# Taps of a gated convolution moved behind the next iteration's products, and a rotary table built inside another convolution's jobs

## The edit

VectorE's `branch_a` is split into `a_front` (the two products) and `a_back` (three taps and the last product). In iterations 4 to 7 of both layers and 1 to 3 of layer 1, the order becomes front of `it`, back of `it - 1`; in layer 0 the back of iterations 0 and 1 comes behind the normalization of the last block. The front waits for `y` of two iterations earlier in place of one. The rotary build is cut into `rope_op(0)` to `rope_op(6)`: 0 stays between iterations 3 and 4, 1 follows iteration 6's front and the back of 5, and 2 to 6 follow the taps of the convolution's jobs 0 to 4 in layer 0. ScalarE's sine moves from between its iterations 5 and 6 into job 6, and `raw` of job 4 waits for `rope_op(3)`.

```diff
@@ scalar: conv @@
+                    if l == 0 and n == 4:
+                        on.wait_ge(*rope_dve.at("f"))
                     act.activation(out=raw[:, 3 + p * 1024:3 + (p + 1) * 1024], in_=src,
                                    func=AF.Copy).then_inc(*cv_act.did(l, n, "raw"))
...
                     if n >= 2:
                         gate_z(l, n - 2)
+                    if l == 0 and n == 6:
+                        on.wait_ge(*rope_dve.at())
+                        act.activation(out=rope[0:64, :], in_=RP["d"][0:64, :], func=AF.Sin).then_inc(*rope_act.did())
...
@@ vector @@
-            def branch_a(l, its):
...
+            def a_front(l, it):
+                u, b = MA["u"], it % 2
+                t_sz, t_h, t_g, t_v = [MA["t%d_%d" % (i, b)] for i in range(4)]
+                o = 2 + it % 4 * 512
+                if it % 4 == 0:
+                    if it == 4:
+                        on.wait_ge(*a_dve.at(l, 2, "y"))
+                    dve.memset(u[:, 0:2], 0.0).then_inc(*a_dve.did(l, it, "u0"))
+                if it >= 2:
+                    on.wait_ge(*a_dve.at(l, it - 2, "y"))
+                on.wait_ge(*pA.at(l, it, 2))
+                on.wait_ge(*a_act.at(l, it, "h"))
+                dve.tensor_tensor(out=u[:, o:o + 512], in0=ps[bankA(it, 2)][:, :], in1=t_h,
+                                  op=ALU.mult).then_inc(*a_dve.did(l, it, "u"))
+                dve.tensor_tensor(out=t_g, in0=ps[bankA(it, 1)][:, :], in1=t_sz, op=ALU.mult).then_inc(*a_dve.did(l, it, "g"))
+
+            def a_back(l, it):
...
+                on.wait_ge(*a_dve.at(l, it, "u"))
+                dve.tensor_scalar(out=t_v, in0=u[:, o:o + 512], scalar1=VC(l, V_CA + j * 3 + 2), scalar2=None,
+                                  op0=ALU.mult).then_inc(*a_dve.did(l, it, "v2"))
+                for k in (1, 0):
+                    on.wait_ge(*a_dve.at(l, it, "v%d" % (k + 1)))
+                    dve.scalar_tensor_tensor(out=t_v, in0=u[:, o - 2 + k:o + 510 + k], scalar=VC(l, V_CA + j * 3 + k),
+                                             in1=t_v, op0=ALU.mult, op1=ALU.add).then_inc(*a_dve.did(l, it, "v%d" % k))
+                on.wait_ge(*a_dve.at(l, it, "v0"))
+                on.wait_ge(*a_dve.at(l, it, "g"))
+                dve.tensor_tensor(out=YT(j, tb * 512, 512), in0=t_v, in1=t_g, op=ALU.mult).then_inc(*a_dve.did(l, it, "y"))
...
@@ vector: conv, behind the taps of job n @@
+                    if l == 0 and n < 5:
+                        rope_op(n + 2)
...
@@ vector: order @@
             norm(0, 1)
-            branch_a(0, [0])
+            a_front(0, 0)
             norm(0, 2)
             for l in range(L):
-                branch_a(l, [0 if l else 1])
+                a_front(l, 0 if l else 1)
                 norm(l, 3)
-                branch_a(l, range(1 if l else 2, 4))
+                for it in range(1 if l else 2, 4):
+                    if l == 0:
+                        a_back(l, it - 2)
+                    a_front(l, it)
+                    if l > 0:
+                        a_back(l, it - 1)
                 if l == 0:
-                    rope_build()
+                    a_back(l, 2)
+                if l == 0:
+                    rope_op(0)
...
-                branch_a(l, range(4, 8))
+                for it in range(4, 8):
+                    a_front(l, it)
+                    a_back(l, it - 1)
+                    if l == 0 and it == 6:
+                        rope_op(1)
+                a_back(l, 7)
                 conv(l)
```

More of the change, by code:

```diff
@@ L981, in scalar @@
                 branch_a(l, range(0 if l else 2, 6))
-                if l == 0:
-                    on.wait_ge(*rope_dve.at())
-                    act.activation(out=rope[0:64, :], in_=RP["d"][0:64, :], func=AF.Sin).then_inc(*rope_act.did())
                 branch_a(l, range(6, 8))
@@ new lines, in a_back @@
+            def a_back(l, it):
+                j, tb, b = it // 4, it % 4, it % 2
+                u, t_g, t_v = MA["u"], MA["t2_%d" % b], MA["t3_%d" % b]
+                o = 2 + tb * 512
+                on.wait_ge(*a_dve.at(l, it, "u"))
[8 more added lines that the diff above has]
+                dve.tensor_tensor(out=YT(j, tb * 512, 512), in0=t_v, in1=t_g, op=ALU.mult).then_inc(*a_dve.did(l, it, "y"))
@@ L1141, in ssd, with rope_op @@
                         decayed(l, c + 1)
-            def rope_build():
+            def rope_op(n):
                 d, q = RP["d"][0:64, :], RP["i"][0:64, :].bitcast(I32)
                 rr = rope[0:64, :]
[L1146 to L1161, removed]
@@ new lines, in rope_op @@
+                if n == 0:
+                    on.wait_ge(*load_pos.at())
+                    dve.tensor_scalar(out=d, in0=d, scalar1=cf[0:64, 512:513], scalar2=cf[0:64, 513:514], op0=ALU.mult,
+                                      op1=ALU.add).then_inc(*rope_dve.did("a"))
+                if n == 1:
+                    on.wait_ge(*rope_dve.at("a"))
+                    dve.tensor_scalar(out=rr, in0=d, scalar1=1.0 / TWO_PI, scalar2=None, op0=ALU.mult).then_inc(*rope_dve.did("t"))
+                if n == 2:
+                    on.wait_ge(*rope_dve.at("t"))
+                    dve.tensor_copy(out=q, in_=rr).then_inc(*rope_dve.did("i"))
@@ new lines, in rope_op @@
+                if n == 3:
+                    on.wait_ge(*rope_dve.at("i"))
+                    dve.tensor_copy(out=rr, in_=q).then_inc(*rope_dve.did("f"))
+                if n == 4:
+                    on.wait_ge(*rope_dve.at("f"))
+                    dve.scalar_tensor_tensor(out=d, in0=rr, scalar=-TWO_PI, in1=d, op0=ALU.mult, op1=ALU.add).then_inc(*rope_dve.did("r"))
+                if n == 5:
+                    on.wait_ge(*rope_dve.at("r"))
+                    dve.tensor_scalar(out=rr, in0=d, scalar1=math.pi, scalar2=-TWO_PI, op0=ALU.is_gt,
+                                      op1=ALU.mult).then_inc(*rope_dve.did("w"))
@@ L1163, in lora @@
+                if n == 6:
+                    on.wait_ge(*rope_dve.at("w"))
+                    dve.tensor_tensor(out=d, in0=d, in1=rr, op=ALU.add).then_inc(*rope_dve.did())
             def lora(l):
```

## What the kernel has to compute

```python
def short_conv_branch(a_h, a_b, a_c, a_z, conv_w):            # branch A
    return a_b * causal_depthwise_conv(a_c * a_h, conv_w) * jax.nn.silu(a_z)
...
def ssd_branch(s_z, s_x, s_b, s_c, s_dt, conv_w, ...):         # branch B
    xbc = jnp.concatenate([s_x, s_b, s_c], axis=-1)
    xbc = jax.nn.silu(causal_depthwise_conv(xbc, conv_w) + conv_b)
    ...
def hybrid_layer(x, cos, sin, ...):
    h = rmsnorm(x, norm_g)
    proj = jnp.einsum('bsd,dc->bsc', h, w_in)
    ...
    y = jnp.concatenate([y_a, y_b, y_c], axis=-1)
    return x + jnp.einsum('bsm,md->bsd', y, w_out)
...
    ang = positions.astype(jnp.float32)[..., None] * inv_freq
    cos, sin = jnp.cos(ang), jnp.sin(ang)                      # rotary table, used in branch C
```

## The kernel as it stood

| | |
|---|---|
| time, median of 3 runs | 945.41 us (943.39 to 1017.1) |
| profiled execution: time, span | 944.71 us, 943.1 us |
| TensorE / VectorE / ScalarE busy | 85% / 59% / 63% |
| chain that ended last: TensorE / ScalarE / issue / VectorE | 64% / 14% / 9% / 8% |
| layer 0: last normalization; iterations 4 to 7 on TensorE | 62.34 us; 74 to 103 us |
| layer 0: rotary operations; sine on ScalarE | 76.19 to 87.6 us; 1.90 us at 90.15 us |
| layer 0: wait of ScalarE for TensorE ahead of `raw` of job 7 | 1.31 us |

### Its profile

One profiled execution on the slowest core, in us unless ns is written; L12 is line 12 of the kernel. 1 busy time (PEld: TensorE's weight loads), 2 busy tenths in 40 slices (PEclk: granted clock), 3 DMA queues, 4 the chain that ended last, 5 costly groups with the idle time before them and its releaser, 6 DMA issues.

```text
span 943.1 us, 17700 instructions; the slowest of 8 cores (936.9 to 943.1 us)
## 1 busy us (share of the span) xinstructions
PE 800.6 (85%) x5878; PEld 440.9 (47%) x5968; DVE 553.8 (59%) x864; ACT 598.2 (63%) x1086; POOL 196.1 (21%) x226
## 2 busy tenths in 40 slices
PE   1789978998965699999999997999797579998995
PEld 0235444443544456664445444554354446565442
DVE  0489655856287355644657466585547735654476
ACT  2562366765489999993432046666559999998332
POOL 1010000027797300001000000003869820000000
PEclk9999989999989799999999999999997989999998
DMA  7983202020000294007870220220000049300045
GB/s 168 273 119 56 34 1 40 12 45 1 1 1 1 31 259 161 1 3 151 214 157 1 35 33 1 40 34 23 1 1 2 2 95 241 115 2 2 0 179 179
DMA packets 46209, 63.98 MB, mean 68 GB/s; under 512 B 5318, under 2 KB 25338, under 8 KB 46042
## 3 DMA queue, kind: packets, MB, share of 16 engines
q1 hardware_dynamic: 25034, 43.52, 14.6%
q0 software_dynamic: 20224, 18.99, 14.2%
q10 hardware_dynamic: 864, 0.35, 0.2%
HBM read 64.74 MB, written 17.45 MB: 87 GB/s over the span
## 4 chain that ended last, share of the span: by engine, by line
PE 64%; ACT 14%; issue 9%; DVE 8%; DMA 3%; POOL 1%; ACTq 0%; DVEq 0%; POOLq 0%
PE psa L388 20%; PE psa L747 11%; PE psa L682 8%; PE psa L642 5%; PE psa L702 4%; PE psa L504 4%; DMA ring<-w_in 3%; ACT yT_sb L875 2%; PE psa L407 2%; ACT xT_sb L908 2%; ACT xn_sb L870 2%; PE psa L396 2%; PE psa L665 2%; DVE scr_sb L1058 2%; ACT yT_sb L889 2%
## 5 line engine op out<-in xcount | busy, mean ns | idle before, releaser
L388 PE MATMUL psa<-xn_sb,ring 128*128 128x512 bf16 (+1 forms) x1087 | 251.3, 387 | 3.7 <-ACT scr_sb L822 1.8
L388 PEld LDWEIGHTS psa<-xn_sb,ring 128*128 128x128 bf16 (+1 forms) x1112 | 110.6, 100 | 135.4 <-issue 16.4
L870 ACT ACTIVATE xn_sb<-psa 128x1024 bf16<-128x1024 f32 (+2 forms) x160 | 138.1, 894 | 6.7 <-PE psa L702 2.0
L776 ACT ACTIVATE xn_sb<-xT_sb 128x512 bf16<-128x512 f32 x96 | 58.8, 627 | 94.0 <-DVE xT_sb L1260 76.7
L1058 DVE SCALAR_TENSOR_TENSOR scr_sb<-scr_sb,vec_sb 128x1024 f32<-128x1024 f32 x72 | 92.1, 1283 | 36.2 <-ACT scr_sb L822 31.2
L1296 POOL DMA_DIRECT2D ring<-w_in x14 | 12.5, 893 | 471.6 <-PE psa L388 276.3
L870 ACT ACTIVATE ring<-psa 128x1024 bf16<-128x1024 f32 (+1 forms) x80 | 71.6, 895 | 3.9 <-PE psa L702 1.5
L1260 DVE TENSOR_TENSOR xT_sb<-xT_sb,psa 128x512 f32<-128x512 f32 x64 | 43.9, 685 | 49.7 <-PE psa L747 49.7
L682 PE MATMUL psa<-xn_sb,scr_sb 128*128 128x512 bf16 (+3 forms) x226 | 63.2, 357 | 6.4 <-ACT xn_sb L870 3.1
L682 PE MATMUL psa<-xn_sb,ring 128*128 128x512 bf16 (+3 forms) x222 | 60.2, 343 | 7.1 <-DVE xn_sb L1205 3.2
L1015 DVE SCALAR_TENSOR_TENSOR xn_sb<-xT_sb,vec_sb,scr_sb 128x512 bf16<-128x512 f32 x64 | 43.8, 745 | 32.7 <-ACT scr_sb L785 32.7
(11 more groups left out here) (182 smaller groups left out, 1502.0 us busy)
## 6 DMA issues: line engine op xcount, KB each, us to landing
xT_sb<-xT SPq DMA_DIRECT2D x64, 256.0 KB, 13.4
x1T<-xT_sb SPq DMA_DIRECT2D x32, 256.0 KB, 5.9
xT_sb<-x1T SPq DMA_DIRECT2D x32, 256.0 KB, 14.4
outT<-xT_sb SPq DMA_DIRECT2D x32, 256.0 KB, 2.5
ring<-w_in POOLq DMA_DIRECT2D x6, 1024.0 KB, 19.0
ring<-w_in POOLq DMA_DIRECT2D x6, 768.0 KB, 7.0
ring<-w_out POOLq DMA_DIRECT2D x2, 1024.0 KB, 18.3
scr_sb<-w_out POOLq DMA_DIRECT2D x4, 512.0 KB, 27.2
```

The lines of the kernel that those rows point to most:

```text
L388: ins = pe.matmul(ps[psi][0:m, :], lhsT=W(s, kc, c0, m), rhs=XN(tb, kc), start=kc == 0, stop=kc == 7)
L776: act.activation(out=XN(tb, c), in_=XT(c, tb * 512, 512), func=AF.Square).then_inc(*sq_ok.did(n, tb, c))
L870: act.activation(out=PT(p)[:, 0:w], in_=psa[:, scores_in(p):scores_in(p) + w], func=AF.Exp, scale=scale).then_inc(*p_act.did(l, p))
```

## On the chip

Change in run time: +0.76%.

The kernel takes 951.56 us (median of 4 runs, 951.13 to 951.86) against 945.31 us before in the same comparison. The ratio is 1.0076 (95% interval 1.0064 to 1.0088): 0.76% of 945.31 us is 7.2 us slower, between 6.0 and 8.3. The forecast was 953.

What follows compares the result with a forecast made beforehand. It took the first layer's branch A as bound by TensorE and the convolution's start by a serial ScalarE and VectorE chain. Terms: -1.0 + 6.0 + 2.6 + 0.6 = +8 us, giving 953 us, in 947 to 958.

Steps and rivals of the forecast that it cites:

- The forecast's rival: Convolution start: a wait not ended by VectorE absorbs the later start downstream, time 944.4 us; no chance of its own given.
- Late taps: Branch A's end, both layers: iteration 6's taps and product run behind iteration 7's products, convolution starts 3.0 us later, 6 us.
- Rotary operations: Layer 0 convolution's first jobs: two operations of 1.22 us and their waits add 2.6 us; later ones fall mostly into waits.
- Earlier normalizations: First layer, iterations 0 to 2: taps no longer hold up normalizations, 1 us gained, limited by ScalarE's reciprocal root.
- The old rotary block: Between iterations 3 and 4: removing the seven operations frees almost nothing, as TensorE ran on through them.
- The sine: ScalarE in the convolution: 1.9 us against a wait of 1.3 us adds 0.6 us.

## Looking back

### Why the prediction was right

The change made the kernel 7.2 us slower (ratio 1.0076, 6.0 to 8.3 us). The forecast was slower by 8 us. The main cause is the late taps: iteration 6's three taps and product were moved behind iteration 7's products, so they run in front of iteration 7's own taps. Iteration 7's output frees the scratch of the convolution, in both layers. ScalarE's first copy for the convolution (`raw`) then starts 8.4 us behind the start of its last silu in branch A in place of 5.5. With the taps of iterations 4 to 7 put back, 5.1 us of the loss went (ratio 1.0022); with two rotary operations also moved out of the convolution's first jobs (a job is 128 features by 1024 tokens), all of it went (0.9994). The forecast's rival, that a wait downstream absorbs the later start, falls with the first of these.

**Late taps, 2 x 3.0 us forecast.** Right. The wait of the `raw` copies for branch A's output grew from 8.8 to 14.6 us, 2 x 2.9. Before, VectorE waited 2.71 us ahead of iteration 7's products. That looked like time to fill, but iteration 6's taps already ran ahead of this wait and held up nothing. Late taps can help only where something behind the products waits for VectorE; in iterations 4 to 7 TensorE did not, as it ran its products for 35.8 us without a break before.

**Rotary operations, 2.6 us for the two ahead of the next link, the rest nearly free.** The mechanism was right, the size in part luck. The next link is ScalarE's silu of the third job (job 2), and it came 2.26 us later behind the first `raw` copy on every core. The stretch from the first `raw` to that of the fifth job (job 4) grew by 3.1 us (22.9 to 26.0). The other 0.9 us was TensorE's: its products in between ran at a granted clock of 0.64 on a core after in place of 0.73 on a core before, and the forecast had no term for that. Moving just the two operations out brought both parts back, 3.0 us in the stretch (26.0 to 23.0) and 3.3 us in the time. The three later ones, 5.8 us of VectorE's work, fell into its waits: behind two of them VectorE still waited 4.17 us before job 4. What counts is whether the chain passes VectorE at that place, not the length of the operation. The two on the chain are single-source operations at 1.21 us; a two-source one on the same 64 x 2048 elements took 2.28 us. By the Trainium skill, "VectorE: DVE Perf Modes", section "What auto-detection actually checks", an operation with a single source and its destination in SBUF, and outer dimensions that are even or equal, can take a mode at twice the rate; the trace agrees, with 2.28 / 1.21 = 1.9.

**Earlier normalizations, 1 us gained.** Right: 0.8 us on every core, from 20.93 to 20.14 us between the normalizations of blocks 1 and 3. ScalarE's reciprocal root bounds it from then on.

**The old rotary block frees nothing when it goes.** True of the old order, and incomplete. The forecast did not see that the late taps of the first half push work behind the last normalization, so that a block kept in its old place would no longer have been free. With the late taps kept throughout and the block put back, the last silu of branch A started 42.4 us behind the last normalization, 1.6 to 3.2 us later than in the changed kernel (40.8 us on cores where TensorE's clock fell on the way, 39.2 on the others), and the time stayed the same, 1.0076. Spreading the operations was thus needed by the other half of the change; only two places for them were badly chosen.

**The sine, 0.6 us.** Too high: from job 4 to job 13 the convolution took 52.05 us in place of 51.76, 0.3 us. The last rotary operation, which moved into this stretch too, is in that; no run moved the sine alone.

**The sum.** By the stretches: -0.8 + 5.8 + 3.1 + 0.3 = 8.4 us, just above the interval of 6.0 to 8.3. That the forecast's sum came so near is in part luck: the rotary and the sine term were each about 0.3 us too high, and the 0.9 us of TensorE's clock made up for it. The other 1.2 us was not pinned down. The time is that of the slowest of eight cores, and which that is differs with the start of the first normalizations (block 1 began between 35.9 and 41.4 us on the eight cores before, and between 38.0 and 40.7 after) and with the falls of TensorE's clock. The core profiled before was the latest of its eight, 943.1 us where the others ended between 936.9 and 939.9. The mean of the eight cores grew by 8.7 us between the two profiled executions, from 938.8 to 947.5, and the slowest by 6.5, from 943.1 to 949.6: the slowest stood 4.3 us above the mean before and 2.1 after.

### What to carry to other kernels

Software pipelining moves the last set of a loop behind everything: before deferring work, ask what waits for the last iteration's output, and end the deferral early where that output frees a buffer for the next stage. A filler belongs in a wait that the profile shows on that engine, not in a place that is merely late. And when one half of a change is undone to price it, look whether the other half has altered what the old place costs: here the kernel with the rotary block put back had the same ratio as the change, 1.0076, because it gave back 2.1 us in the convolution and lost about as much in branch A, and only the stretches told. And look at TensorE's granted clock before putting a longer stretch down to the instructions that were moved into it: 0.9 of the 3.1 us here was in TensorE's products.

### What the runs showed of the hardware

TensorE's granted clock fell for a short while on some cores and not on others, in the same code. After the change, the stretch from 72 to 88 us, in iterations 4 to 7 of branch A, on core 7 and then on core 1 (us, busy time and count of TensorE, its weight loads, VectorE, ScalarE and GpSimd, granted clock, DMA share, GB/s):

```profile
72.00:88.00 16.00, 16.00 (x69) 6.95 (x68) 9.86 (x17) 2.00 (x4) 0.00 (x0) 0.91 0.35 46
```

```profile
72.00:88.00 16.00, 16.00 (x83) 7.31 (x80) 11.23 (x20) 2.17 (x4) 0.00 (x0) 1.00 0.49 71
```

Both are busy throughout, one at 0.91 of full speed over the stretch. On core 7 the granted clock was 0.50, the lower level (1.2 GHz), from 71.5 to 74.9 us; in the 3.5 us before, TensorE was busy throughout at full clock (2.4 GHz) on both cores. The cores with such a fall took 40.6 to 40.8 us from the last normalization to the silu, the others 39.2: 1.5 us that comes and goes from core to core, more than the 0.8 us that the earlier normalizations gain. In the profiled executions it hit two cores of eight before, four after, and six in each of the two kernels with rotary operations moved early; whether the change had a part in that was not tested.
